# Splitting twelve weight quarters on ScalarE and VectorE instead of by GpSimd's transfers

## What was changed

The quarters leave GpSimd's queue. SyncE's queue loads each one raw into an F32 tensor that lies at the address of its slot's `lo`, as soon as the quarter that used the slot before is done. ScalarE copies it, rounded, to `hi` (`high_quarter`, mostly at the places where it wrote `-hi` before), and VectorE subtracts in place, `lo = raw - hi` (`low_quarter`). TensorE's order stays; its quarter now waits for VectorE's subtraction. GpSimd's list has the other entries in an order of its own: each gate load is now issued ahead of the low part of the pair before it.

```diff
@@ -59,9 +59,8 @@
 
 
 
-ENTRIES = [("X", 0), ("X", 1), ("G", 0), ("q", 0), ("X", 2), ("q", 1), ("X", 3), ("q", 2), ("G", 1), ("V", 0), ("q", 3),
-           ("G", 2), ("F", 0), ("q", 4), ("G", 3), ("q", 5), ("V", 1), ("F", 1), ("q", 6), ("V", 2), ("q", 7),
-           ("F", 2), ("q", 8), ("F", 3), ("q", 9), ("V", 3), ("q", 10), ("q", 11)]
+ENTRIES = [("G", 0), ("X", 2), ("X", 3), ("G", 1), ("V", 0), ("G", 2), ("F", 0), ("G", 3), ("V", 1), ("F", 1), ("V", 2),
+           ("F", 2), ("F", 3), ("V", 3)]
 ENTRY = {nj: e for e, nj in enumerate(ENTRIES)}
 RAW = 2
 WARM = 16
@@ -111,8 +110,10 @@
 
         with ExitStack() as c:
             with ExitStack() as first:
-                raw = sb("raw", [P, 2 * D], c=first)
-                raw1 = sb("raw1", [P, 2 * D], c=first)
+                flat = [sb(f"flat{i}", [P, 2 * D], c=first) for i in range(2 * SLOTS)]
+            raw, raw1 = flat[0], flat[1]
+
+            unsplit = [flat[2 * LAID.index(i) + 1] for i in range(SLOTS)]
             hi, lo = [None] * SLOTS, [None] * SLOTS
             for i in LAID:
                 hi[i] = sb(f"hi{i}", [P, 2, KD, P], F32R, c)
@@ -209,6 +210,8 @@
         piece_landed = [sem(f"piece_landed{i}") for i in range(len(PIECES))]
         high_landed = [sem(f"high_landed{i}") for i in range(SLOTS)]
         low_landed = [sem(f"low_landed{i}") for i in range(SLOTS)]
+        unsplit_landed = [sem(f"unsplit_landed{i}") for i in range(SLOTS)]
+        quarter_high, quarter_low = sems("quarter_high quarter_low")
         gate_high_landed, gate_low_landed = sems("gate_high_landed gate_low_landed")
         wout_landed = [sem(f"wout_landed{i}") for i in range(4)]
         pnw_landed, params_landed, end_landed = sems("pnw_landed params_landed end_landed")
@@ -260,6 +263,9 @@
         def chunks(t_, w=P):
             return t_[:].rearrange("p (c t) -> p c t", t=w)
 
+        def pair_view(t_):
+            return t_[:].rearrange("p (s k c) -> p s k c", s=2, k=KD)
+
         def piece_view(t_, i):
 
             k = PIECES[i]
@@ -284,7 +290,7 @@
             if name == "G":
                 return j + 1
             n = PAIR[name, j]
-            return sum(SLOT[m] == SLOT[n] for m in range(RAW, n + 1))
+            return sum(SLOT[m] == SLOT[n] for m in range(RAW, n + 1) if PAIRS[m][0] != "q")
 
         def landed(e, low):
             name, j = ENTRIES[e]
@@ -294,8 +300,11 @@
 
         def wait_low(eng, e):
 
-            assert e >= RAW
             eng.wait_ge(*landed(e, True))
+
+        def quarter_landed(q):
+            n = PAIR["q", q]
+            return unsplit_landed[SLOT[n]], 16 * sum(SLOT[m] == SLOT[n] for m in range(n + 1) if PAIRS[m][0] == "q")
 
         def slot_before(n):
 
@@ -339,6 +348,12 @@
                 sp.dma_start(fresh[:], fresh_d).then_inc(params_landed, 16)
                 load_half(1)
 
+                for q in range(NQ):
+                    n = PAIR["q", q]
+                    if n >= SLOTS:
+                        sp.wait_ge(*pair_done(slot_before(n)))
+                    sp.dma_start(unsplit[SLOT[n]][:], pairs[n]).then_inc(quarter_landed(q)[0], 16)
+
                 def load_out(i):
                     sp.dma_start(WO[i][:], w_out[i]).then_inc(wout_landed[i], 16)
 
@@ -392,7 +407,7 @@
                 def low_part(e):
 
                     name, j = ENTRIES[e]
-                    pool.wait_ge(minus_high, e - RAW + 1)
+                    pool.wait_ge(minus_high, e + 1)
                     to = gwl if name == "G" else lo[SLOT[PAIR[name, j]]]
                     pool.dma_start(to[:], source(e), accum_op=ALU.add).then_inc(landed(e, True)[0], 16)
 
@@ -426,45 +441,31 @@
                 step(pool.memset(mfl_c[:], M_FLOOR))
                 pool.wait_ge(x_landed[KD - 2], 16)
                 high("G", 0)
-                high("q", 0)
                 high("X", 2)
-                high("q", 1)
                 low("G", 0)
-                low("q", 0)
                 lru_constants()
                 low("X", 2)
-                low("q", 1)
 
                 high("X", 3)
-                high("q", 2)
+                high("G", 1)
                 low("X", 3)
-                high("G", 1)
-                low("q", 2)
                 low("G", 1)
 
                 high("V", 0)
-                high("q", 3)
+                high("G", 2)
                 low("V", 0)
-                high("G", 2)
-                low("q", 3)
                 low("G", 2)
 
                 high("F", 0)
-                high("q", 4)
+                high("G", 3)
                 low("F", 0)
-                high("G", 3)
-                low("q", 4)
                 low("G", 3)
 
-                high("q", 5)
                 high("V", 1)
-                low("q", 5)
                 low("V", 1)
 
                 high("F", 1)
-                high("q", 6)
                 low("F", 1)
-                low("q", 6)
                 pool.wait_ge(own_scanned, KD)
                 step(pool.memset(keep[:], 1))
                 step(pool.memset(keep[:].rearrange("p (c t) -> p c t", t=P)[:, :, 0:1], 0))
@@ -483,23 +484,13 @@
                                    pattern=[[SUB, P // SUB], [1, SUB]], channel_multiplier=-1).then_inc(masks_ready, 1)
 
                 high("V", 2)
-                high("q", 7)
                 low("V", 2)
-                low("q", 7)
                 high("F", 2)
-                high("q", 8)
                 low("F", 2)
-                low("q", 8)
                 high("F", 3)
-                high("q", 9)
                 low("F", 3)
-                low("q", 9)
                 high("V", 3)
-                high("q", 10)
                 low("V", 3)
-                high("q", 11)
-                low("q", 10)
-                low("q", 11)
                 pool.wait_ge(f_scaled, NH)
                 pool.memset(S[:], 0.0).then_inc(scores_zeroed, 1)
 
@@ -515,7 +506,7 @@
                         nc.scalar.preload_act_table_set(name)
 
                 LOG_EXP, SIGMOID = "natural_log_exp_and_others", "sigmoid_and_others"
-                negated = [RAW]
+                negated = [0]
 
                 def minus_part(name, j):
 
@@ -528,6 +519,11 @@
                     else:
                         i = SLOT[PAIR[name, j]]
                         A(lo[i][:], hi[i][:], ACT.Copy, scale=-1.0).then_inc(minus_high, 1)
+
+                def high_quarter(q):
+                    i = SLOT[PAIR["q", q]]
+                    act.wait_ge(*quarter_landed(q))
+                    A(hi[i][:], pair_view(unsplit[i]), ACT.Copy).then_inc(quarter_high, 1)
 
                 def first_tap(i):
                     act.wait_ge(x_scaled, i + 1)
@@ -647,6 +643,7 @@
                 A(der[:, TMP + 2], der[:, TMP + 2], ACT.Exp, scale=-1.0).then_inc(param_exps, 1)
 
                 minus_part("G", 0)
+                high_quarter(0)
                 act.wait_ge(square_sums_done, 1)
                 act.wait_ge(pool_step, 4)
                 for half in range(2):
@@ -656,12 +653,10 @@
                     A(rstd_b[:, t], rstd_b[:, t], ACT.Exp, scale=-0.5).then_inc(rstd_ready, 1)
                 first_tap(0)
                 first_tap(1)
-                minus_part("q", 0)
                 conv_high(0)
                 conv_high(1)
                 minus_part("X", 2)
                 first_tap(2)
-                minus_part("q", 1)
 
                 for b in range(NB):
                     last = b == NB - 1
@@ -677,18 +672,19 @@
                     lru_decay(2 * b)
                     lru_decay(2 * b + 1)
                     if not last:
-                        minus_part("q", b + 2)
+                        high_quarter(b + 1)
                         minus_part("G", b + 1)
                         conv_high(2 * b + 2)
                         conv_high(2 * b + 3)
                     else:
-                        minus_part("q", 5)
+                        high_quarter(4)
                     lru_factor(2 * b)
                     lru_factor(2 * b + 1)
                     if b < NB - 2:
                         first_tap(2 * b + 4)
                     if last:
                         minus_part("V", 1)
+                        high_quarter(5)
                 for p in range(NB):
                     table(SIGMOID)
                     if p in (1, 2):
@@ -699,12 +695,12 @@
                     if p == 0:
                         gate_sigmoid(0)
                     if p in (1, 2):
-                        minus_part("q", (None, 7, 9)[p])
+                        high_quarter((None, 7, 9)[p])
                     table(LOG_EXP)
                     log_f(2 * p)
                     hist_decay(2 * p)
                     if p == 3:
-                        minus_part("q", 11)
+                        high_quarter(11)
                     table(SIGMOID)
                     forget_gate(2 * p + 1)
                     if p == 0:
@@ -717,7 +713,7 @@
                     if p < 3:
```

(15 more changed lines are left out.)

## The program it belongs to

```python
u = rmsnorm(h, pre_norm_w)
p = einsum('bsd,de->bse', u, w_in)                     # 1024 -> 6 * 1024
lru_x, lru_gate, q, f_raw, v, hgrn_gate = split(p)
xc = causal_depthwise_conv(lru_x, conv_w, conv_b)      # 4 taps
y_lru = rg_lru(xc, w_a, b_a, w_x, b_x, lam) * silu(lru_gate)
f = lb + (1 - lb) * sigmoid(f_raw)
o = hgrn2_chunked(silu(q), 1 - f, v, log(f))           # heads of 128
y_hgrn = rmsnorm(o, gnorm_w) * silu(hgrn_gate)
h = h + rmsnorm(concat(y_lru, y_hgrn) @ w_out, post_norm_w)
```

## Baseline

| | before |
|---|---|
| median of 3 runs | 442.19 us (440.62 to 443.67) |
| profiled execution | 440.51 us, span 438.8 us (slowest core) |
| TensorE busy | 416.9 us, 95% |
| VectorE busy | 229.7 us, 52% |
| ScalarE busy | 246.3 us, 56% |
| GpSimd's queue of transfers | 50.33 MB, 48.8% of 16 engines |
| SyncE's queue of transfers | 16.30 MB, 11.7% |
| TensorE's longest wait, for gwl of gates(1) | 5.6 us |
| other waits of TensorE | 4.4 us at most each |

### One profiled run, no edit

How to read it: one execution, slowest core, us unless ns; L and a number is a source line. 1 busy time by engine, 2 the same in 40 slices (tenths; PEclk the granted TensorE clock), 3 DMA queues, 4 the chain that set the end, 5 groups by cost and what they waited for, 6 DMA issues and landing times.

```text
span 438.8 us, 5756 instructions; the slowest of 8 cores (432.6 to 438.8 us)
## 1 busy us (share of the span) xinstructions
PE 416.9 (95%) x2448; PEld 366.2 (83%) x2448; DVE 229.7 (52%) x252; ACT 246.3 (56%) x231; POOL 57.3 (13%) x99
## 2 busy tenths in 40 slices
PE   6999999994999999999989999999999999899995
PEld 5786887884888899988889988999888989899673
DVE  0597985129846953826634114411255151997962
ACT  1792566377686596479666017630276284467521
POOL 0011383111021012000103201011001111000000
PEclk9799999996999999999999999999999999999999
DMA  6982937889059529803923975566846779555201
GB/s 112 315 271 66 216 80 132 252 166 282 32 112 185 183 36 200 245 0 61 223 102 60 229 193 96 193 108 181 193 86 201 163 137 266 203 193 196 93 0 48
DMA packets 11113, 67.00 MB, mean 153 GB/s; under 512 B 1616, under 2 KB 1616, under 8 KB 4944
## 3 DMA queue, kind: packets, MB, share of 16 engines
q0 software_dynamic: 7488, 50.33, 48.8%
q1 hardware_dynamic: 3456, 16.30, 11.7%
q10 hardware_dynamic: 144, 0.00, 0.0%
HBM read 66.11 MB, written 0.52 MB: 152 GB/s over the span
## 4 chain that ended last, share of the span: by engine, by line
PE 46%; DVE 15%; ACT 12%; DMA 10%; issue 10%; POOL 4%; SPq 2%; DVEq 0%; ACTq 0%
PE prod L1295 13%; PE prod L1283 12%; PE mix L1295 5%; DMA gwh<-gates 4%; PE prod L1477 4%; DMA hi<-pairs 4%; DVE I L859 3%; PE mix L1339 2%; DMA raw<-pairs 2%; ACT lo L530 2%; DVE SB L922 2%; DVE XC L846 2%; DVE I L961 2%; PE prod L1472 2%; PE mix L1364 1%
## 5 line engine op out<-in xcount | busy, mean ns | idle before, releaser
L1283 PE MATMUL prod<-xh,hi 128*128 128x512 f32 x208 | 81.3, 391 | 0.7 <-DMA lo<-pairs 0.7
L1283 PE MATMUL prod<-xl,hi 128*128 128x512 f32 x208 | 81.0, 389 | 0.0
L1283 PE MATMUL prod<-xh,lo 128*128 128x512 f32 x208 | 81.0, 389 | 0.0
L1295 PE MATMUL prod<-hi,xh 128*128 128x256 f32 x256 | 73.4, 287 | 0.3 <-DMA lo<-pairs 0.3
L1295 PE MATMUL prod<-lo,xh 128*128 128x256 f32 x256 | 72.4, 283 | 0.0
L1295 PE MATMUL prod<-hi,xl 128*128 128x256 f32 x256 | 72.4, 283 | 0.0
L530 ACT ACTIVATE lo<-hi 128x2048 fp32r<-128x2048 f32 x22 | 41.9, 1904 | 33.6 <-DMA hi<-pairs 33.6
L1295 PEld LDWEIGHTS prod<-hi,xh 128*128 128x128 f32 x256 | 49.1, 192 | 0.6 <-issue 0.5
L1295 PEld LDWEIGHTS prod<-hi,xl 128*128 128x128 f32 x256 | 49.1, 192 | 0.0
L1295 PEld LDWEIGHTS prod<-lo,xh 128*128 128x128 f32 x256 | 49.1, 192 | 0.0
L1283 PEld LDWEIGHTS prod<-xh,hi 128*128 128x128 f32 x208 | 39.1, 188 | 9.0 <-issue 1.1
(11 more groups left out here) (225 smaller groups left out, 754.4 us busy)
## 6 DMA issues: line engine op xcount, KB each, us to landing
hi<-pairs POOLq DMA_DIRECT2D x22, 1024.0 KB, 6.6
lo<-pairs POOLq DMA_DIRECT2D x22, 1024.0 KB, 8.9
WO<-w_out SPq DMA_DIRECT2D x4, 2048.0 KB, 9.8
gwh<-gates POOLq DMA_DIRECT2D x4, 512.0 KB, 9.4
gwl<-gates POOLq DMA_DIRECT2D x4, 512.0 KB, 8.2
raw<-pairs SPq DMA_DIRECT2D x3, 512.0 KB, 13.0
XC<-xT SPq DMA_DIRECT2D x3, 512.0 KB, 13.8
I<-xT SPq DMA_DIRECT2D x2, 512.0 KB, 8.3
```

The source lines that it names most:

```text
L1283: ins = M(product(g)[:, half * HALF:(half + 1) * HALF], w[:, i % 2, k], u[:, half, k], start=(first and k == 0), stop=(last and k == KD - 1))
L1295: ins = M(out_, u[:, c // 4, k, t], w[:, :, k], start=(first and k == 0), stop=(last and k == KD - 1))
```

## Expected

TensorE was taken to bound the kernel; block 0 about zero, block 1 +4, block 2 +16, quarters 4 and 11 and tail +2, clock +1 made +23 us, less some slack: 464 us, 8 times in 10 between 455 and 471.

## On the chip

Slower: a run takes 6.5% more time than it did.

The changed kernel takes 471.9 us (median of 4 runs) against 442.5 us of the kernel before on the same chip: slower, with a ratio of 1.065, 95% interval 1.059 to 1.071. The range had ended at 471. The profiled execution took 469.81 us, its slowest core 468.1 us; that is 29.3 us more than the 438.8 us before.

What follows compares the result with a forecast made beforehand.

Steps and rivals of the forecast that it cites:

- TensorE bounds the kernel and waits at the quarters: Recurrence: TensorE, busy 95% of the span in fixed order, stalls 5 to 6, 6 and 16 us at quarters 1 to 3.
- The moments behind these waits: Block 0: scan ends near 101; blocks 1 and 2: TensorE arrives near 139 and 170, splits end near 144.5 and 186.
- the prediction's own gains: VectorE's chain in the recurrence moves up by 7 us in block 0 and about 3 to 4 us in the others.
- The subtraction takes 2.3 us: VectorE gets twelve subtractions over 2048 columns, each taking about 2.3 us.
- The gate weights come earlier: Twelve transfers leave GpSimd's queue; the 5.6 us wait of gates(1) and ScalarE's idle time before each gate copy go.
- The stall of block 0 replaces the old wait at no net cost: Block 0: a 5 to 6 us stall at quarter 1 replaces the 5.6 us at the gates, about zero net.
- Three dips of the clock for one cost "about +1": Dips of TensorE's granted clock after three stalls instead of one cost about +1 us.
- Quarters 4 and 11 and the tail "about +2": Quarters 4 and 11, and the tail of VectorE's work, together cost about +2 us.
- slack I can't see: An unsized deduction from the +23 us sum for unseen slack, giving a forecast of 464 us.

## Review

### Why the direction was right and the size was not

The main cause of the 29.3 us: the subtraction that finishes the weights of quarter b+1 stands in VectorE's list behind the last scan of block b, and TensorE, which works in a fixed order, wants the quarter earlier. With the same subtractions in VectorE's idle time, some 20 us ahead of the last scan in each block, the kernel took 438.2 us instead of 471.9; with the work done there but TensorE told only behind the last scan, 463.6 us.

- **TensorE bounds the kernel and waits at the quarters: right.** The trace of the changed kernel shows waits of 5.7, 5.7 and 15.9 us before quarters 1, 2 and 3. The prediction had 5 to 6, 6 and 16, from where TensorE stood and where VectorE's last scan ended.
- **The moments behind these waits: off, and partly lucky.** By the prediction's own gains the last scan of block 0 would have ended at 110.2 - 7 = 103.2 us, not near 101, the split of block 1 at 145.2 to 146.2, not 144.5, and that of block 2 at 182.7 to 183.7, not 186. In the trace the scan of block 0 ended at 99.9 us, 10.4 us earlier than before, and the split of block 1 at 145.6. In block 2 TensorE arrived at 173.7 us and the split ended at 189.6, against 170 and 186: both some 3.6 us late, so their difference, the wait, stayed at 16.
- **The subtraction takes 2.3 us: right**, 2.28 us measured. Its amount was no cost by itself: with those of quarters 1 to 3 moved, the same 27.4 us of subtractions were in a kernel that took 438.2 us, 1.2% less than the 442.6 us of the one before.
- **The gate weights come earlier: right.** TensorE's 5.6 us wait for them went, and ScalarE, which had waited 2.8 to 3.7 us before three of its four gate copies, no longer did. With the three splits moved early this gain shows alone: the gate products of block 3 ended 7.4 us earlier than in the kernel before. How much of it the smaller queue gave and how much the new order of GpSimd's list is open.
- **The stall of block 0 replaces the old wait at no net cost: right.** The gate products of block 1 ended at 118.3 us instead of 118.8.
- **Three dips of the clock for one cost "about +1": wrong, and this is the step that failed.** After each wait the granted clock stood at 0.50, the 1.2 GHz level, and a quarter ran 5.2 to 5.5 us instead of 2.9. Filling those waits with matmuls that nobody reads took 7.1 us off the time (464.8 us). Quarter 11 lost another 1.3 us in the same way (4.42 us against 3.11), and the kernel before had paid 1.7 us for its own dip behind the gate wait (12.6 us for products that take 10.9), which fell away: 7.1 + 1.3 - 1.7 = 6.7 us net. That is 5.7 us more than the term had.
- **Quarters 4 and 11 and the tail "about +2": right.** The gap to the kernel before grew by 3.5 us from the gate products of block 3 to the end of quarter 11: 2.2 us by a wait of 3.3 us before quarter 11 where there had been one of 1.1, and 1.3 us by the clock just named. After it the gap did not grow.
- **Taking off a little for "slack I can't see": wrong.** The terms made +23 us, which is 465 us; the forecast said 464. The traces show no such slack: behind the recurrence TensorE is busy almost without a break in both kernels (50.0 us of the 50 between 300 and 350 us in each), so what was lost by the gate products of block 3 stayed lost.

With the clock at 6.7 us instead of 1 the sum is +28.7 us, 471 us, where 471.9 us were measured. With the three waits filled the kernel took 464.8 us, 22.2 more than the 442.6 of the kernel before; the prediction's terms without its clock term make +22, and the two clock terms left in that difference, +1.3 and -1.7 us, all but cancel. The range, 455 to 471, was built around the sum with the small clock term, and so missed by a microsecond at its upper end.

### What to carry to other kernels

When work moves from a transfer queue to an engine that works through a list, look up in the old timeline when the consumer takes the result and put the work before that moment, in a gap that the list already has; how many microseconds of work it is says little. Price a new wait of TensorE twice, as the wait and as the stretch behind it at half clock: here a 5.7 us wait cost 1.9 to 2.6 us more, depending on the core. A wait that TensorE had anyway, like the 5.6 us for the gate weights, has such a second price too (1.7 us), and taking it away gives that back.

### What was not expected

- The clock was down within the longest wait already (0.50 from 180 to 190 us). What it costs behind the wait does not follow the wait's length: on the slowest core of the changed kernel waits of 5.69, 5.68 and 15.91 us were followed by quarters of 5.23, 5.49 and 5.49 us for 2.87 us of work, but on core 0 the one of 15.91 us by a quarter of 4.38 us. With the subtractions early and TensorE told late, two waits of 3.54 us were followed by 5.49 and 4.29 us.
- Waits of 3.3 us before quarter 11 cost anything from nothing to 2.4 us. With the three splits moved early, six cores show such a quarter with 4.6 us and two with 3.1 us; in the kernel with the filled waits the eight cores range from 3.10 to 5.46 us. With quarter 11's subtraction moved forward as well the wait was 1.1 us, and the quarter took 3.1 us on all eight cores. Why equal waits are followed by different stretches of half clock stays open here.
- Matmuls whose result nobody reads made the slower kernel 7.1 us faster, by keeping the granted clock at 1.00 through the wait.
